# Layer 0 halo scores of a two-layer encoder: four products a chunk made three, with the queries' lo parts of two heads in one block-diagonal operand

## The diff under test

A halo step's score chunk is computed with three products instead of four. The two with the queries' hi parts stay, one for each head. The two with the queries' lo parts become one: its stationary operand QB has the lo part of one head's 64 halo queries in rows and columns 0 to 63, that of the other head in rows and columns 64 to 127, and zeros elsewhere; its moving operand KH has the keys' hi parts of the two heads, one head over the other. The product of queries lo and keys lo, which the four products had, is no longer in the sum. ScalarE now writes KH with one copy of the key group from PSUM, and then the hi halves of KX from KH with two copies; VectorE takes the keys' lo parts against KH. The lo parts of the halo queries are written once, into QB, and only those of the own queries twice. The program's reserve for dynamic DMA is set to 1024, and 9 KB a partition are taken for KH and QB.

```diff
--- before.py
+++ after.py
@@ -512,6 +512,8 @@
         ss, var, rstd = [put(name, [P, NT]) for name in ("ss", "var", "rstd")]
         sd, r0, nt1, nt2 = [at(name, [P, NT], F32, r_kt + 32 * i) for i, name in
                             enumerate(("sd", "r0", "nt1", "nt2"))]
+        KH = [put(f"KH{p}", [P, SEQ], F32R) for p in range(HB // 2)]
+        QB = put("QB", [P, HB // 2, P], F32R)
         assert top[0] <= nc.sbuf_usable_end, (top[0], nc.sbuf_usable_end)
 
         def bank(name):
@@ -568,6 +570,7 @@
         s_sum = sem("packed_products_added")
         s_byhi = sem("hi_products_copied")
         s_part0 = sem("hi_products_added_to_halo")
+        s_kx = [sem(f"pair_keys_hi_by_head{p}") for p in range(HB // 2)]
         s_sg = sem("halo_gates_by_head")
         s_gx = [sem(f"last_gates_by_head{n}") for n in range(DM // CB)]
         s_scores = sem("scores_ready")
@@ -804,9 +807,14 @@
                                            ACT.Copy, scale=rstd[:, gr.i:gr.i + 1])
             elif gr.what == "K":
                 wait(act, s_scores, chunk_no(gr.n, 0))
+                keys = KH[gr.i // 2]
+                nc.scalar.activation(keys[:, token_range(gr)], j[:, 0:width(gr)], ACT.Copy).then_inc(s_jhi, 1)
+                act.wait_ge(s_jhi, gr.e + 1)
                 for h in range(2):
                     ins = nc.scalar.activation(KX[own(h), gr.i // 2 * 2 + h, token_range(gr)],
-                                               j[own(h), 0:width(gr)], ACT.Copy)
+                                               keys[own(h), token_range(gr)].bitcast(F32), ACT.Copy)
+                ins.then_inc(s_kx[gr.i // 2], 1)
+                return
             elif gr.what == "Q":
                 wait(act, s_scores, chunk_no(gr.n, 0))
                 for h in range(2):
@@ -856,14 +864,17 @@
                 for h in range(2):
                     head = gr.i // 2 * 2 + h
                     ins = nc.vector.tensor_tensor(KX[other(h), head, tok], j[own(h), 0:width(gr)],
-                                                  KX[own(h), head, tok].bitcast(F32), ALU.subtract)
+                                                  KH[gr.i // 2][own(h), tok].bitcast(F32), ALU.subtract)
             elif gr.what == "Q":
+                if gr.n == 0:
+                    dve.wait_ge(s_qz, 1)
                 for h in range(2):
                     head = 2 * gr.i + h
-                    for (tokens, lo), (_, hi) in zip(query_places(LO, head), query_places(HI, head)):
-                        for rows in (own(h), other(h)):
-                            ins = nc.vector.tensor_tensor(lo[rows, :], j[own(h), tokens],
-                                                          hi[own(h), :].bitcast(F32), ALU.subtract)
+                    nc.vector.tensor_tensor(QB[own(h), gr.i, own(h)], j[own(h), 0:HD],
+                                            halo_queries(head)[own(h), :].bitcast(F32), ALU.subtract)
+                    for rows in (own(h), other(h)):
+                        ins = nc.vector.tensor_tensor(queries(head, LO, 1)[rows, :], j[own(h), HD:QR_TOKENS],
+                                                      queries(head, HI, 1)[own(h), :].bitcast(F32), ALU.subtract)
             elif gr.what == "G":
                 rows, sg = gate_place(gr.i)
                 ins = nc.vector.tensor_tensor(sg, j[rows, 0:CB], sg, ALU.mult)
@@ -1064,26 +1075,34 @@
             first = (3 if head % 2 else 5) if i else head % 2
             return QX[:, hl, head // 2, HD * first:HD * first + P]
 
+        def halo_queries(head):
+            pair = QX[:, HI, head // 2, :]
+            return pair[:, 2 * HD:3 * HD] if head % 2 else pair[:, 0:HD]
+
         def pe_scores(w, s):
             kind, h, i, k0, nk, chunks = step(w, s)
             if h // 2 not in [step_rows(w, n)[0] // 2 for n in range(s)]:
                 pair = h // 2
                 pe.wait_ge(s_j, 1 + GROUP[f"Q.{w}.{pair}"].g)
                 pe.wait_ge(s_j, 1 + max(GROUP[f"K.{w}.{2 * pair}"].g, GROUP[f"K.{w}.{2 * pair + 1}"].g))
+                pe.wait_ge(s_kx[pair], 2 * (w + 1))
             if (w, s) == (0, 0):
                 pe.wait_ge(s_fd, 5)
             if i == 0 and w == 0:
-                pe.wait_ge(s_qz, 1)
+                pe.wait_ge(s_qz, 2)
             for e, (j0, nj) in chunks:
                 c = chunk_no(w, s) + e
                 wait(pe, s_sdone, c - 1)
                 o = S[c % 2][:, 0:P * nj]
                 diagonal = kind == "B" and j0 + nj == nk
-                products = [(head, hl) for head in ((h,) if i else (h, h + 1)) for hl in range(2)]
-                for head, hl in products:
-                    mm = nc.tensor.matmul(o, queries(head, hl, i), KX[:, head, P * (k0 + j0):P * (k0 + j0 + nj)],
-                                          start=((head, hl) == products[0]),
-                                          stop=((head, hl) == products[-1] and not diagonal))
+                keys = slice(P * (k0 + j0), P * (k0 + j0 + nj))
+                if i:
+                    products = [(queries(h, hl, i), KX[:, h, keys]) for hl in range(2)]
+                else:
+                    products = [(queries(head, HI, i), KX[:, head, keys]) for head in (h, h + 1)]
+                    products.append((QB[:, h // 2, :], KH[h // 2][:, keys]))
+                for n, (lhsT, rhs) in enumerate(products):
+                    mm = nc.tensor.matmul(o, lhsT, rhs, start=(n == 0), stop=(n == len(products) - 1 and not diagonal))
                 if diagonal:
                     mm = nc.tensor.matmul(S[c % 2][:, P * (nj - 1) + (0 if i else HD):P * nj],
                                           identR[:], triR[:] if i else tripR[:], start=False, stop=True)
@@ -1759,7 +1778,8 @@
                         pool_bias(*item[1:])
                     elif what == "zeros":
                         pool.wait_ge(s_hlo, hlo_number(1, 1))
-                        nc.gpsimd.memset(QX[:, :, :, HD:2 * HD].bitcast(F32), 0.0).then_inc(s_qz, 1)
+                        nc.gpsimd.memset(QB[:].bitcast(F32), 0.0).then_inc(s_qz, 1)
+                        nc.gpsimd.memset(QX[:, HI, :, HD:2 * HD].bitcast(F32), 0.0).then_inc(s_qz, 1)
                     elif what == "fold":
                         pool.wait_ge(s_idr, 1)
                         nc.gpsimd.tensor_tensor(foldI[:], ident[:, 0:HD], ident[:, HD:P], ALU.add).then_inc(s_foldi, 1)
@@ -1861,7 +1881,7 @@
         arrays.update(whole)
         arrays.update(const)
         in_maps.append({f"in_{name}": a for name, a in arrays.items()})
-    nc = _bacc.Bacc("TRN2", target_bir_lowering=False, num_devices=1)
+    nc = _bacc.Bacc("TRN2", target_bir_lowering=False, num_devices=1, dynamic_dma_scratch_size=1024)
     build_program(nc, [(name[3:], a.shape) for name, a in in_maps[0].items()])
     r = _run(nc, in_maps, core_ids=list(range(CORES)))
     return _np.concatenate([r.results[core]["out"] for core in range(CORES)])[None]
```

## The program it belongs to

```python
def layer_ab(x, norm_g, w_in, rel_bias, f_bias, w_out):
    h = rms_norm(x, norm_g)
    proj = h @ w_in
    qa, ka, va, qb, kb, vb, f_logit, gate = split_cols(
        proj, [W_A, W_A, W_A, W_B, W_B, W_B, N_HEADS_B, W_A + W_B])
    ya = chunked_relbias_attention(heads(qa, N_HEADS_A), heads(ka, N_HEADS_A),
                                   heads(va, N_HEADS_A), rel_bias)
    yb = forgetting_attention(heads(qb, N_HEADS_B), heads(kb, N_HEADS_B),
                              heads(vb, N_HEADS_B), log_f)
    y = jnp.concatenate([ya.reshape(b, s, W_A), yb.reshape(b, s, W_B)], axis=-1)
    return x + (y * jax.nn.silu(gate)) @ w_out
...
def chunked_relbias_attention(q, k, v, rel_bias):      # mixer A: own chunk of 64 and 8 before
    sc = jnp.einsum('bcqhd,bckhd->bchqk', qc, kb).astype(jnp.float32) * (d ** -0.5)
    sc = jnp.where(valid[None, :, None, None, :], sc + bias[None, None], NEG_INF)
    p = jax.nn.softmax(sc, axis=-1).astype(v.dtype)
    out = jnp.einsum('bchqk,bckhd->bcqhd', p, vb)
...
def forgetting_attention(q, k, v, log_f):              # mixer B: all keys up to the query
        sc = jnp.einsum('bhqd,bshd->bhqs', qi, k).astype(jnp.float32) * scale
        sc = sc + ci[..., None] - cum_k[:, :, None, :]
        sc = jnp.where((kpos[None, :] <= qpos[:, None])[None, None], sc, NEG_INF)
        p = jax.nn.softmax(sc, axis=-1).astype(v.dtype)
        return jnp.einsum('bhqs,bshd->bqhd', p, v)
...
def sliding_window_sink_gqa(q, k, v, sinks):           # layer 1: own chunk and the one before
...
```

## Where the time went without the edit

| what | value |
|---|---|
| time before, median of 3 runs | 373.46 us (372.25 to 374.88) |
| profiled execution, its own time | 377.29 us |
| span of its slowest core (core 3) | 374.8 us |
| spans of the 8 cores | 371.1 to 374.8 us |
| TensorE products, busy | 359.3 us, 96% of the span |
| VectorE busy | 242.0 us, 65% |
| ScalarE busy | 219.2 us, 58% |
| GpSimd busy | 157.7 us, 42% |
| granted TensorE clock, core 3 | 0.953 |
| score products of layer 0 (L1084) | 128, 28.4 us |

### Its profile

One profiled execution on the slowest core, in us unless ns is written; L12 is line 12 of the kernel. 1 busy time (PEld: TensorE's weight loads), 2 busy tenths in 40 slices (PEclk: granted clock), 3 DMA queues, 4 the chain that ended last, 5 costly groups with the idle time before them and its releaser, 6 DMA issues.

```text
span 374.8 us, 6792 instructions; the slowest of 8 cores (371.1 to 374.8 us)
## 1 busy us (share of the span) xinstructions
PE 359.3 (96%) x2478; PEld 338.3 (90%) x2478; DVE 242.0 (65%) x645; ACT 219.2 (58%) x438; POOL 157.7 (42%) x127
## 2 busy tenths in 40 slices
PE   6799999999999999999999999999999999999992
PEld 5699988899999999999888999999998888989881
DVE  1988677746386357344372954646587798788865
ACT  2559792736376535442353637362677587999952
POOL 0003446500437627260005505461641728987990
PEclk9688999989999999999999999999989999889997
DMA  6999630611533053302140380042658438995301
GB/s 178 325 322 341 209 112 2 166 63 45 209 113 114 0 152 86 104 2 96 74 168 2 113 247 7 9 150 28 245 177 281 135 132 305 268 350 175 126 14 56
DMA packets 19984, 53.41 MB, mean 142 GB/s; under 512 B 5472, under 2 KB 7520, under 8 KB 19952
## 3 DMA queue, kind: packets, MB, share of 16 engines
q1 hardware_dynamic: 19808, 52.96, 44.0%
q10 hardware_dynamic: 144, 0.03, 0.1%
HBM read 51.64 MB, written 0.56 MB: 139 GB/s over the span
## 4 chain that ended last, share of the span: by engine, by line
PE 84%; DVE 7%; ACT 5%; DMA 2%; issue 2%; DVEq 0%; ACTq 0%
PE J L721 59%; PE PV L1108 6%; PE S L1084 6%; PE T L1015 6%; DMA SMALL<-in_small 2%; PE S L721 2%; PE T L721 2%; ACT WR L627 1%; DVE L L1160 1%; PE PV L1122 1%; PE PV L721 1%; ACT LP L1388 1%; DVE xt L950 1%; DVE KX L858 1%; PE PV L1379 0%
## 5 line engine op out<-in xcount | busy, mean ns | idle before, releaser
L632 POOL TENSOR_TENSOR W<-WRAW,W 128x1024 fp32r<-128x1024 f32 x45 | 108.1, 2417 | 144.9 <-ACT W L627 144.5
L721 PE MATMUL J<-W,hT 128*128 128x256 f32 x792 | 104.9, 289 | 0.3 <-DVE W L632 0.3
L721 PE MATMUL J<-hT,W 128*128 128x512 f32 (+2 forms) x576 | 101.6, 332 | 0.0
L721 PEld LDWEIGHTS J<-W,hT 128*128 128x128 f32 x792 | 99.6, 197 | 0.8 <-DVE W L632 0.6
L721 PEld LDWEIGHTS J<-hT,W 128*128 128x128 f32 x576 | 88.8, 191 | 7.2
L627 ACT ACTIVATE W<-WRAW 128x1024 fp32r<-128x1024 f32 x48 | 49.3, 1053 | 1.6 <-DMA WRAW<-in_w_in 1.4
L1020 ACT ACTIVATE PT<-T 128x512 fp32r<-128x512 f32 (+2 forms) x56 | 24.6, 486 | 24.2 <-PE T L1015 20.0
L1128 ACT ACTIVATE L<-L,negm 128x640 f32<-128x640 f32 (+2 forms) x24 | 23.3, 970 | 23.4 <-DVE negm L1160 23.2
L808 ACT ACTIVATE KX<-J 64x512 fp32r<-64x512 f32 (+1 forms) x32 | 16.8, 525 | 28.4 <-DVE J L735 28.2
L1024 DVE TENSOR_TENSOR PT<-T,PT 128x512 fp32r<-128x512 f32 (+2 forms) x56 | 28.6, 546 | 3.3 <-ACT PT L1020 3.0
L632 POOL TENSOR_TENSOR WR<-WRRAW,WR 128x1024 fp32r<-128x1024 f32 x11 | 26.1, 2399 | 9.2 <-ACT WR L627 9.2
(11 more groups left out here) (192 smaller groups left out, 562.7 us busy)
## 6 DMA issues: line engine op xcount, KB each, us to landing
WRAW<-in_w_in SPq DMA_DIRECT2D x48, 512.0 KB, 5.5
WRRAW<-in_w_out SPq DMA_DIRECT2D x16, 512.0 KB, 6.3
xt<-in_xt SPq DMA_DIRECT2D x8, 512.0 KB, 11.5
XN<-in_x_rows SPq DMA_DIRECT2D x8, 512.0 KB, 11.2
BIAS_B<-cum_forget SPq DMA_DIRECT2D x8, 512.0 KB, 5.9
HK<-in_ext_bias SPq DMA_DIRECT2D x8, 192.0 KB, 3.9
WVFRAW<-in_w_first SPq DMA_DIRECT2D x4, 264.0 KB, 9.1
X<-in_x_rows SPq DMA_DIRECT2D x2, 512.0 KB, 4.5
```

Of the source, the lines that this page charges most:

```text
L632: eng.tensor_tensor(parts[LO], raw, parts[HI].bitcast(F32), ALU.subtract)\
L721: mm = nc.tensor.matmul(bank_of(gr)[:, 0:width(gr)], lhsT, rhs, start=(m == 0), stop=(m == per - 1))
```

## Expected

TensorE was taken to bound the kernel: 373.5 us before, minus 2.9 for products taken off the halo score steps, plus 0.6 for later ScalarE work, gives 371.2 us, range 369.4 to 373.9.

## On the chip

About level: a run takes 0.33% less time than it did.

The changed kernel takes 372.62 us, median of 20 runs, against 374.13 us before, median of 20. The ratio is 0.9967, with a 95% interval of 0.9955 to 0.9978: 1.2 us less, between 0.8 and 1.7 us. Some runs on either side were disturbed, on one die or both, and are left out of the ratio.

A forecast was written before the change was run, and what follows sets the result against it.

The forecast's parts named there:

- The saving: Eight halo query steps of layer 0: score chunks go from four products to three, a quarter of 11.6 us, 2.9 us less.
- a product taken off should come off the end almost in full: Halo score steps: TensorE's busy time equals the window there, so the 2.9 us should nearly all shorten the kernel.
- the 0.6 us charged as given back: Exponential and transposed copies queued behind ScalarE's key groups, above all at the start of the last window: 0.6 us lost.
- These two stretches: From 60 to 110 us and from 217 to 260 us, where halo score steps stand and TensorE was read as always busy.
- The second part of the same term: ScalarE's full copies of 16 key groups, 8.4 us in all, were expected mostly hidden, with 0.6 us charged.
- The keys are ready no later: Key groups: VectorE starts the lo part after one copy instead of two, beside ScalarE's later copies, so keys come no later.
- One row: Profile row for 60 to 110 us, from which ScalarE was said to be busy for 30.6 of 50 us.
- the rival side: Several window changes: TensorE stands for half of the 8.4 us of copies, 373.5 - 2.9 + 4.2 = 374.8 us; no separate chance given.
- The way it named: Rival's route at several window changes: extra ScalarE copies push probabilities and weight splits late, so TensorE waits, 4.2 us.

## Afterwards

### Why the prediction was right in direction and wrong in size

Forecast were 373.5 - 2.9 + 0.6 = 371.2 us, 2.3 us less. Measured were 1.2 us less (0.8 to 1.7). The main cause of the outcome: TensorE's score steps became shorter by 2.8 us, and 1.6 us of it came back as waits of TensorE on VectorE and ScalarE, whose chains the change leaves as long as they were (1.0 us, lost as well with the product left out and nothing added) or makes longer (0.4 us at the start of the last window, read from the timelines; the cause of the other 0.2 us is open).

- **The saving (forecast 2.9 us) was right.** The eight halo steps went from eight products to six, 1.63 to 1.23 us over all keys and 1.17 to 0.89 us over the band, 2.77 us by start times.
- **The failed step: "a product taken off should come off the end almost in full", and with it the 0.6 us charged as given back, where 1.6 us was.** It took a TensorE busy for 50 of 50 and for 43 of 43 us for one that is never held up. These two stretches hold three of the eight halo steps, and there 1.1 of 1.2 us did come off. Of the 1.56 us taken off the other five steps 1.09 us came back, besides the 0.42 us at the start of the last window. In the trace before, TensorE was busy for 16.88 of 17.00 us around the place of the largest loss, but for 35.00 of 35.00 us in the stretch from 135 to 170 us, where 0.09 us came back too. A stretch of an engine that is always busy says that something runs all the time; it doesn't say that what comes next wouldn't have waited had the engine come earlier. At the first halo step of the third window VectorE works without a gap from the lo parts of the keys through the biased scores to the lo part of the probabilities, and the value products start when it is done. All of the 0.41 us was lost there, and it was lost as well in the kernel that only leaves the product out (value products 2.03 us ahead, where TensorE had been 2.45 us ahead right behind the score step). That kernel lost 1.0 us in such places, without one added copy; the mean span of its eight cores was 2.0 us below before (1.6 to 2.4), and not 2.7 us. The largest could have been read from the trace before, by following VectorE's row between the halo step and the value products.
- **The second part of the same term, ScalarE's copies, was named, and in the right place; that its 0.6 us comes out is partly luck.** At the start of the last window 0.42 us is lost, where TensorE waited 0.61 us instead of 0.27 us for VectorE behind ScalarE. That place was forecast. The other 0.19 us, near 170 us, is lost only with the whole change, at a place that was not named and for a reason that is open. With the copies added and the score steps at their old length the kernel took as long as before (ratio 1.0006, 0.9986 to 1.0026); but in that trace TensorE's clock was 0.81 at the start of the last window on all cores, and at that clock the whole change loses next to nothing there either (waits of 0.16 us on six of eight cores). So what the copies cost depends on how fast TensorE gets there.
- **"The keys are ready no later" held, but was the wrong question.** VectorE did start on the keys as early (its idle time before them fell from 1.6 to 1.0 us), and the key group of ScalarE over 512 columns grew from 1.20 to 1.87 us. What stood behind it on ScalarE, the copies of transposed probabilities, came 0.57 to 0.59 us later.
- **One row was misread, without consequence.** ScalarE was said to be busy for 30.6 of 50 us; that is VectorE's figure, and ScalarE's is 23.6 us. It has more room than was thought.
- **The forecast of the rival side (374.8 us, half of the 8.4 us of copies exposed) did not come about.** At most 0.6 of 8.5 us was exposed on the core that the account follows. The way it named, weight splits made late, does exist: on 8 of 24 cores of the changed kernels at the full clock TensorE waited for one at the start of the first window, up to 0.40 us, though for at most 0.03 us on the slowest core of a trace.
- **The clock isn't needed for the answer.** The 1.17 us are made up ahead of layer 1. A fall to 0.5 for 3.4 us in layer 1 costs a core about 1 us and strikes the kernels with and without the change, 1 to 4 cores of 8 in a trace. With the waits there filled by products no core fell, and the time, 0.9951 of before (0.9931 to 0.9970), is not told apart from the change's 0.9967. The times don't rule out that the clock took a small part of the gain, and nothing shows that it did.
- **What stays open:** why the gated output near 170 us starts 0.82 us behind its product in the changed kernel and 0.47 us in the others, which is the 0.19 us; and whether another order on VectorE and ScalarE together would free the 0.41 us. Moving the probabilities ahead of the scores on VectorE alone gave the kernel before 0.38 us at the value products, 0.26 us from the next halo step on, and the changed one 0.09 us, since ScalarE's longer key group then held VectorE up by 0.36 us.

### What to carry to other kernels

To price work taken off the busiest engine, follow, from each place where it is taken off, to the next instruction of that engine that needs another engine's result, and look whether that other engine was working without a gap up to it: if so, the saving ends there, however full the busy share is. Take the saving away alone, with nothing added, and align the two traces by the engine's own instructions; a ratio of 0.995 with an interval of 0.5% can't tell 1.2 from 2.7 us, the mean of all cores' spans does (2.0 us, 1.6 to 2.4), and the start times show each 0.1 us. Look at the granted clock of the very place before a run is taken to show that nothing is lost there. Work added to an engine with half its time free is still paid for where something on the path stands behind it in that engine's queue.

### What the hardware showed that was not expected

ScalarE's copies of the keys take longer from SBUF than they did from PSUM: 631 instead of 592 ns for 64x512, 496 instead of 458 ns for 64x352. Changing the source of a copy to a tile in SBUF was taken for free; over the 32 copies it is 1.2 us of ScalarE beside the 8.5 us of the new ones. The same program took 374 us on one chip and 380 us on another, with the granted clock at 0.81 in stretches of 3 to 23 us in the traces of the second; the profiled execution of before on the first chip (377.29 us) had such stretches too. At 0.81 TensorE comes later, and work that it waits for at the full clock fits in: the wait at the start of window 4 was 0.16 us instead of 0.27 or 0.61 us.

A weight split of VectorE took longer where it began while GpSimd was in a split of its own: 1.22 us with no overlap, 1.50 us with 0.41 us, 2.58 us with 1.49 us. Near 326 us GpSimd's began while VectorE's was under way, and there it was GpSimd that took longer (5.73 us for two splits, elsewhere 4.77). ScalarE's copies beside it, from SBUF to SBUF too, did not lengthen it (1.22 us beside 1.07 us of such a copy).
